# Combine stage of a two-block transformer kernel: 128-column sums of squares, an earlier fourth turn and ones products in waits; expert choice: last softmax ahead of the one-hots

## The diff under test

In the combine stage the weights of the sums of squares become 128 columns wide instead of two (only two columns of the result are read), the fourth row tile is turned after half of the first pair's sums, and VectorE adds only half of the first pair before it sums the fourth row tile. Products of ones with ones (`keep_going`) into an unused bank are put after the experts' last product (18), at the start of the combine stage (26), and after its first two turns (4 each).

In the expert choice the subtraction ahead of each exponential goes before the one-hots; for the last tile the softmax is finished before the last reduction of the one-hots. ScalarE's last loop of four batches is written out, so that the last exponential stands after the third of them. The dots and gathers are due earlier. In the tail the dots stand between the one-hots of a batch instead of behind them, and the count of 0 to 127 is loaded once, in the choice stage.

```diff
                     down(s)
+                keep_going(k, 7, 18)
...
-        weights, gain = sb("mid_weights", [P, KC, 2]), sb("mid_gain", [P, KC])
+        weights, gain = diagonal[:].rearrange("p a t n -> p (a t) n"), sb("mid_gain", [P, KC])
...
-                def sums(i):
-                    for c in range(KC):
+                def sums(i, chunks=range(KC)):
+                    for c in chunks:
                         pe.wait_ge(*squared.at(i * KC + c + 1))
                         for j in range(2):
-                            mm = nc.tensor.matmul(k.psum[:, sum_banks[j], 2 * i:2 * i + 2], square[:, c % 4, j * P:(j + 1) * P], weights[:, c],
+                            mm = nc.tensor.matmul(k.psum[:, sum_banks[j], i * P:(i + 1) * P], square[:, c % 4, j * P:(j + 1) * P], weights[:, c],
                                                   start=c == 0, stop=c == KC - 1)
...
+                keep_going(k, 7, 26)
                 for t in range(3):
                     turn(t)
-                sums(0)
+                    if t < 2:
+                        keep_going(k, 7, 4)
+                sums(0, range(KC // 2))
                 turn(3)
+                sums(0, range(KC // 2, KC))
                 sums(1)
...
                 for t in range(3):
                     sum_rows(t)
-                add(0)
+                add(0, range(KC // 2))
                 sum_rows(3)
-                add(1)
+                add(0, range(KC // 2, KC))
+                add(1, range(KC))
...
-                    due = 0 if b < 8 else 4 + (b - 8) * (EARLY_DOTS - 4) // (early_batches - 13)
+                    due = 0 if b < 8 else 4 + (b - 8) * (EARLY_DOTS - 4) // (early_batches - 16)
...
-                        while dots < min(EARLY_DOTS, (calls - 5) * EARLY_DOTS // 36):
+                        while dots < min(EARLY_DOTS, (calls - 5) * EARLY_DOTS // 33):
...
                     if t >= 1:
                         finish(t - 1)
+                        dve.wait_ge(ready, 3 * t)
+                    nc.vector.tensor_tensor(expo[:], best[:], best[:, :, 0:1].broadcast_to([P, H, K]), ALU.subtract).then_inc(ready, 1)
...
-                        step(nc.vector.tensor_reduce(picked[:, s, t % 2], hot[:], AX.X, ALU.add))
-
+                        if t == TT - 1 and s == 1:
+                            finish(t)
+                        nc.vector.tensor_reduce(picked[:, s, t % 2], hot[:], AX.X, ALU.add).then_inc(ready if s == 1 else step.sem, 1)
...
-                    nc.vector.tensor_tensor(expo[:], best[:], best[:, :, 0:1].broadcast_to([P, H, K]), ALU.subtract).then_inc(ready, 1)
-                finish(TT - 1)
...
+                for b in range(SLOTS * last_loop, SLOTS * (last_loop + 1)):
+                    hidden_scalar(k, act, b, b)
+                    if b % SLOTS == SLOTS - 2:
+                        exp(TT - 1)
+                for t in range(TT - 2, TT):
+                    copy(t)
...
-    dots_behind = (2, 2, 2, 2, 2, 2, 3, 3)
+    dots_within = (2, 2, 3, 3, 2, 2, 2, 2)
...
-            sp.dma_start(iota[:], k.d["iota"]).then_inc(loaded, 16)
...
-                    for blk, part, at in steps_behind(r) + (steps_within(r + 1) if r + 1 < body else []):
+                    started, due = g + r > 0, dots + dots_within[r]
+                    for i, (blk, part, at) in enumerate(steps_behind(r) + (steps_within(r + 1) if r + 1 < body else [])):
                         hot_rows(2 * steps * g + at)
+                        if (started or i > 0) and dots < due:
+                            row_dot(k, dve, dots, k.x_rows)
+                            dots += 1
```

More of the change, by code:

```diff
@@ L1782, in combine_projection_stage @@
         square, diagonal = sb("rows_square", [P, 4, PAIR]), sb("mid_diagonal", [P, 2, TT, P])
-        weights, gain = sb("mid_weights", [P, KC, 2]), sb("mid_gain", [P, KC])
+        weights, gain = diagonal[:].rearrange("p a t n -> p (a t) n"), sb("mid_gain", [P, KC])
         root, factor, mean, both = (sb(f"mid_{n}", [P, TT]) for n in ("root", "factor", "mean", "both"))
         by_bank = lambda part: part[:].rearrange("p (i j) -> p j i", j=2)
-        total = k.psum[:, sum_banks[0]:sum_banks[1] + 1, 0:4].rearrange("p j (i s) -> p j i s", s=2)
+        total = k.psum[:, sum_banks[0]:sum_banks[1] + 1, 0:PAIR].rearrange("p j (i n) -> p j i n", n=P)[:, :, :, 0:2]
         with nc.Block(no_gpsimd_drain=True) as block:
@@ L1862, in sum_rows, with add @@
                                                    ALU.mult, ALU.add).then_inc(summed.sem, 1)
-                def add(i):
+                def add(i, chunks):
                     dve.wait_ge(*turned.at(2 * (i + 1)))
-                    for c in range(KC):
+                    for c in chunks:
                         part = k.x[:, c, i * PAIR:(i + 1) * PAIR]
@@ L1869, in add @@
                                                        part, ALU.mult, ALU.add).then_inc(added.sem, 1)
-                step(nc.vector.memset(weights[:, :, 0], 1.0))
+                step(nc.vector.memset(weights, 1.0))
                 nc.vector.tensor_tensor(weights[:, :, 1], gain_final, gain_final, ALU.mult).then_inc(at_vector, 1)
@@ L2343, in mix_query_stage @@
     k.acts, k.pairs = late(tail, "hid_acts", [P, 2, 2, DENSE]), late(tail, "pairs", [P, 3, DENSE])
+    k.iota = late(tail, "iota", [P, P])
     k.rows, k.row_hid, k.row_gate = late(tail, "rows", [P, ROW_SLOTS, D]), late(tail, "row_hid", [P, PAIRS]), late(tail, "row_gate", [P, PAIRS])
@@ L2680, in sb @@
             return scope.enter_context(nc.sbuf_tensor(name, shape, dt))
-        ramp = sb("choice_ramp", [P, K])
+        ramp = k.iota[:, 0:K]
         top, index_u, index = sb("sub_top", [P, 2 * H, K]), sb("sub_index_u", [P, 2 * H, K], U32), sb("sub_index", [P, 2 * H, K])
@@ L2692, in _ @@
             def _(sp):
-                sp.dma_start(ramp[:], k.d["iota"][:, 0:K]).then_inc(loaded, 16)
+                sp.dma_start(k.iota[:], k.d["iota"]).then_inc(loaded, 16)
                 for i in range(2):
@@ L2776, in _ @@
                         step(nc.vector.tensor_tensor(hot[:], place_f[:].unsqueeze(2).broadcast_to([P, PAIRS, K]),
-                                                     ramp[:].unsqueeze(1).broadcast_to([P, PAIRS, K]), ALU.is_equal))
+                                                     ramp.unsqueeze(1).broadcast_to([P, PAIRS, K]), ALU.is_equal))
                         between(t)
@@ L2782, in _ @@
                         between(t)
-                        step(nc.vector.tensor_reduce(picked[:, s, t % 2], hot[:], AX.X, ALU.add))
+                        if t == TT - 1 and s == 1:
+                            finish(t)
+                        nc.vector.tensor_reduce(picked[:, s, t % 2], hot[:], AX.X, ALU.add).then_inc(ready if s == 1 else step.sem, 1)
+                        if s == 0:
+                            step.n += 1
                     if t == 0:
+                        dve.wait_ge(ready, 2)
                         step(nc.vector.scalar_tensor_tensor(place_f[:], picked[:, 0, 0], float(PEER_KEYS), picked[:, 1, 0], ALU.mult, ALU.add))
                         nc.vector.tensor_scalar(k.row_index[:], place_f[:], 1.0, None, ALU.mult).then_inc(k.row_read.sem, 1)
-                    nc.vector.tensor_tensor(expo[:], best[:], best[:, :, 0:1].broadcast_to([P, H, K]), ALU.subtract).then_inc(ready, 1)
-                finish(TT - 1)
                 while dots < EARLY_DOTS:
@@ L2796, in exp @@
                 def exp(t):
-                    act.wait_ge(ready, 2 * t + 1)
+                    act.wait_ge(ready, 3 * t + 1)
                     nc.scalar.activation(expo[:], expo[:], ACT.Exp).then_inc(exped, 1)
@@ L2810, in _ @@
                                          ACT.Copy).then_inc(x_copied.sem, 1)
+                last_loop = CHOICE_LOOPS[TT] - 1
                 for t in range(TT):
-                    with act.Fori(CHOICE_LOOPS[t], CHOICE_LOOPS[t + 1]) as g:
+                    with act.Fori(CHOICE_LOOPS[t], min(CHOICE_LOOPS[t + 1], last_loop)) as g:
                         for r in range(SLOTS):
                             hidden_scalar(k, act, SLOTS * g + r, r)
-                    exp(t)
-                    if t >= 2:
+                    if t < TT - 1:
+                        exp(t)
+                    if t == TT - 2:
                         copy(t - 1)
-                copy(TT - 1)
+                for b in range(SLOTS * last_loop, SLOTS * (last_loop + 1)):
[4 more added lines that the diff above has]
+                    copy(t)
             @block.tensor
@@ L2822, in turn @@
                 def turn(t):
-                    pe.wait_ge(ready, 2 * t + 2)
+                    pe.wait_ge(ready, 3 * t + 3)
                     if t >= 3:
@@ L2851, in peer_tail_stage @@
     hot, used, copied, row_gelu = (k.sem(f"gates_{s}") for s in ("hot", "used", "copied", "row_gelu"))
-    loaded, earlier_loads = stage_loads(k, 1 + KC // 2)
+    loaded, earlier_loads = stage_loads(k, KC // 2)
```

(9 more changed lines are left out.)

## The program it belongs to

```python
# end of block 1: mixture of experts, two experts per token, then a norm
x = x + gate_f * hierarchical_moe(h, ...)
x = rms_norm(x, g_final)
# start of block 2: a norm again, then the projections
h = modulate(rmsnorm(x, g_pre_mix[l]), sh1, sc1)
...
# end of block 2: product-key memory ("peer")
q = rmsnorm((xt @ w_query).reshape(T, PEER_HEADS, 2, PEER_PK_DIM))
s = jnp.einsum('thpd,pnd->thpn', q, sub_keys)
s1, i1 = lax.top_k(s[:, :, 0], PEER_TOPK)
s2, i2 = lax.top_k(s[:, :, 1], PEER_TOPK)
cand = (s1[..., :, None] + s2[..., None, :]).reshape(T, PEER_HEADS, n_cand)
best, pos = lax.top_k(cand, PEER_TOPK)
eidx = jnp.take_along_axis(cidx, pos, axis=-1)
gate = jax.nn.softmax(best, axis=-1)
act = gelu(einsum('td,thkd->thk', xb, u_tab[ib])) * gb
out = einsum('thk,thkd->td', act, v_tab[ib])
```

## The kernel as it stood

| | before |
|---|---|
| time, median of 3 runs (lowest to highest) | 2849.2 us (2843.31 to 2850.67) |
| the profiled execution's own time | 2853.84 us |
| its span | 2851.7 us |
| mean granted TensorE clock, share of full speed | 0.954 |
| TensorE busy | 2648.4 us (93%) |
| VectorE busy | 1807.2 us (63%) |
| ScalarE busy | 1073.9 us (38%) |
| GpSimd busy | 930.1 us (33%) |

### Its profile

How to read it: one execution, slowest core, us unless ns; L and a number is a source line. 1 busy time by engine, 2 the same in 40 slices (tenths; PEclk the granted TensorE clock), 3 DMA queues, 4 the chain that set the end, 5 groups by cost and what they waited for, 6 DMA issues and landing times. The chain is left out here.

```text
span 2851.7 us, 36581 instructions
## 1 busy us (share of the span) xinstructions
PE 2648.4 (93%) x13853; PEld 2154.9 (76%) x13857; DVE 1807.2 (63%) x3177; ACT 1073.9 (38%) x1724; POOL 930.1 (33%) x468
## 2 busy tenths in 40 slices
PE   7997996889889999999897999999999989999999
PEld 4776772333367878878785899999999978888887
DVE  6968443111140628529754099998888967888888
ACT  3325732222232332137633233334555533333333
POOL 0011121222213431021142347887223233444442
PEclk8996997999979999999998999999999999999999
DMA  7830046999633345300222136877588799999995
GB/s 314 330 118 1 1 156 256 396 421 358 262 133 128 123 160 201 133 30 1 110 98 84 66 137 237 286 275 260 195 292 315 297 392 366 374 386 383 386 386 217
DMA packets 135609, 646.25 MB, mean 227 GB/s; under 512 B 21680, under 2 KB 22576, under 8 KB 91184
## 3 DMA queue, kind: packets, MB, share of 16 engines
q1 hardware_dynamic: 86512, 483.81, 45.1%
q0 software_dynamic: 48384, 158.38, 14.9%
q10 hardware_dynamic: 576, 2.27, 0.2%
HBM read 620.26 MB, written 75.50 MB: 244 GB/s over the span
## 5 line engine op out<-in xcount | busy, mean ns | idle before, releaser
L195 PE MATMUL psum<-h_hi,w_hi 128*128 128x384 f32 (+1 forms) x1808 | 665.7, 368 | 25.5 <-DVE h_lo L570 7.0
L197 PE MATMUL psum<-h_hi,w_lo 128*128 128x384 f32 (+1 forms) x1808 | 652.9, 361 | 0.0
L196 PE MATMUL psum<-h_lo,w_hi 128*128 128x384 f32 (+1 forms) x1808 | 652.6, 361 | 0.0
L176 POOL TENSOR_TENSOR w_lo<-ring,w_hi 128x2048 fp32r<-128x2048 f32 x46 | 214.9, 4673 | 743.3 <-ACT w_hi L169 558.5
L195 PEld LDWEIGHTS psum<-h_hi,w_hi 128*128 128x128 f32 x1808 | 342.7, 190 | 61.4 <-issue 23.3
L197 PEld LDWEIGHTS psum<-h_hi,w_lo 128*128 128x128 f32 x1808 | 342.1, 189 | 34.2
L196 PEld LDWEIGHTS psum<-h_lo,w_hi 128*128 128x128 f32 x1808 | 342.6, 189 | 32.4 <-issue 1.9
L2550 ACT ACTIVATE w_hi<-ring 128x2048 fp32r<-128x2048 f32 x127 | 242.5, 1909 | 219.8 <-PE psum L197 197.1
L195 PE MATMUL psum<-w_hi,a_hi 128*128 128x512 f32 x768 | 301.5, 393 | 12.5 <-DVE w_lo L2558 8.8
L196 PE MATMUL psum<-w_lo,a_hi 128*128 128x512 f32 x768 | 300.4, 391 | 0.0
L197 PE MATMUL psum<-w_hi,a_lo 128*128 128x512 f32 x768 | 300.2, 391 | 0.0
(11 more groups left out here) (493 smaller groups left out, 4582.4 us busy)
## 6 DMA issues: line engine op xcount, KB each, us to landing
ring<-in_weights SPq DMA_DIRECT2D x199, 1024.0 KB, 6.8
w_expert_in<-in_experts_in SPq DMA_DIRECT2D x32, 2048.0 KB, 12.0
hid_dram<-hid_acts SPq DMA_DIRECT2D x64, 384.0 KB
gates_dram<-block_gates SPq DMA_DIRECT2D x24, 1024.0 KB
hid_tiles<-hid_dram SPq DMA_DIRECT2D x64, 384.0 KB
gate_tiles<-gates_dram SPq DMA_DIRECT2D x15, 1536.0 KB, 12.3
o<-in_ada_later SPq DMA_DIRECT2D x16, 1024.0 KB, 6.3
w_expert_down<-in_experts_down SPq DMA_DIRECT2D x16, 1024.0 KB
```

Of the source, the lines that this page charges most:

```text
L176: eng.tensor_tensor(lo, slot(k, n), hi.bitcast(F32), ALU.subtract).then_inc(k.w_ready, 1)
L195: k.nc.tensor.matmul(out, hi, x_hi, start=start, stop=False)
L196: k.nc.tensor.matmul(out, hi, x_lo, start=False, stop=False)
L197: return k.nc.tensor.matmul(out, lo, x_hi, start=False, stop=stop)
```

## Forecast, written ahead of the run

TensorE was taken to bound the kernel almost everywhere, with gains where it waits: 12 us in the combine stage, 4 us at the choice's end, 1 us for the tail's clock and 1 us for dots, 18 us: 2831 us (2819 to 2842).

## On the chip

Run time stayed within half a per cent, down by 0.42%.

The changed kernel takes 2834.49 us, the median of 7 runs (2831.10 to 2842.18), against 2848.14 us for the kernel before (7 runs, 2843.04 to 2854.40). The ratio is 0.9958 with a 95% interval of 0.9944 to 0.9972, so the change gives some 8 to 16 us.

A forecast was written before the change was run, and what follows sets the result against it.

The forecast's parts named there:

- The ones products: Combine stage: they fill TensorE's wait and keep its clock up; sums and fourth turn shrink to about 8 us, gain 8 us.
- strongest case against a gain: Combine stage: ones end too early, clock falls, 64 wide sums take 16 us instead of 13.8; about 2851 us in all.
- The earlier fourth turn: Combine stage: lets VectorE's adds and ScalarE's squares run beside the sums and turn; counted within the same 8 us.
- The spreading products: Combine stage, behind the sums: these products gain about 1 us.
- The first projections at full clock: Behind the combine stage's sums: 20 us at 0.83 of full clock would run at full clock, about 3 us gained.
- The end of the choice: End of expert choice: VectorE's reordered work saves half of TensorE's 7.73 us wait, 4 us.
- The clock at the start of the tail: Start of the tail: a shorter gap ahead of it leaves TensorE's clock higher, 1 us.
- The dots between the one-hots: Tail: placing the dots between the one-hots should give about 1 us.

## Looking back

### Why the prediction was right in its total, and where its reasons were not

The prediction was 2831 us (2819 to 2842), and 2834.49 us was measured. Its largest term came out in size, but for a cause that it did not name, and of the 18 us that it added up the traces show 14.9: the first projections, the end of the choice and the clock of the tail came to some 6 us less than forecast, the dots to 2.9 us more. So the nearness of the total is in part luck.

**The ones products were to fill the wait of 12.6 us ahead of the first turn and keep the clock up, and so shorten the sums: 8 us. Size right, cause wrong.** In the combine stage the stretch from the first turn (the first row tile made feature-major) to the end of the second sums fell from 23.9 to 16.2 us. But without any ones product the changed kernel took 2832.72 us, and with the ones alone added to the kernel before, the stretch from the first turn to the first projection product stayed at 30.8 us, where it had been 30.9. The main cause of the measured gain is the width of the sums of squares. With only their weights widened from 2 to 128 columns, the kernel took 0.9964 of the time before (0.9950 to 0.9979), and the stretch up to the first projection fell to 25.2 us; the whole change brings it to 22.2. The traces show what happens. TensorE runs at one of two levels, 1.2 or 2.4 GHz. In the kernel before, it issued two-column sums back to back for 6.8 and 7.0 us, and the granted clock stayed at 0.50. With ones products ahead of two-column sums it came to them at 1.00 and fell to 0.50 within 0.8 and 1.2 us of the first (two kernels). With 128-column sums in the same place it held at 1.00 with the ones, and without them rose from 0.50 to 1.00 after some 2.2 us (two kernels). Whether short waits of 0.6 and 0.9 us just ahead of the two-column sums had a part in the fall, no run tells; with the wide sums they did no harm. The Trainium skill (TensorE: Matmul & The Clock Gate, Part 1, "What's actually happening") says that a monitor switches the clock between two levels by how busy TensorE has lately been. The two levels agree with the rows here. The profile's busy time, though, does not go with the level: TensorE was busy 6.00 of 6.00 us in the window in which the clock fell, 0.58 on average, and as fully in one in which it stood at 1.00. So a fall of the clock has to be read from the granted clock and not from the busy time.

**The sums' width stood in the prediction only as a cost.** Its strongest case against a gain was that 64 sums of 128 columns at 0.25 us each would take 16 us instead of 13.8 us. Widened alone, the 64 took 8.7 us (4.84 + 3.84), since the clock rose while the first of them ran.

**The earlier fourth turn** was counted in the same 8 us. With wide sums and no ones it took the stretch up to the first projection from 25.2 to 22.9 us, 2.3 us: the wait of 1.02 us ahead of the second sums is gone, and the spreading products behind the sums took 1.39 instead of 2.07 us. With two-column sums and the ones it took the stretch only from 30.8 to 29.3 us, 1.5 us: there TensorE's own chain of sums, at half clock and busy throughout, is the limit.

**The spreading products (factors spread over the partitions), 1 us: right.** Eight took 1.16 us instead of 2.07.

**The first projections at full clock, 3 us: missed.** Their first 7 us still ran at 0.62 on average, and from the first of them to the next spreading products it was 13.5 us, where it had been 13.8. The prediction took the clock to hold through two gaps of 2.4 us behind the sums, in which TensorE waits for VectorE, and it did not. With both gaps filled with ones the clock stayed at 1.00 and the projections up to the token rows took 44.9 instead of 47.4 us, so the term was sized well, for a thing that the change does not do. That filling was longer than the gaps and gave its gain back; a shorter one was not tried.

**The end of the choice, half of the wait of 7.73 us: 2.3 us instead of 4.** TensorE's wait for VectorE at the end of the expert choice fell to 0.47 us. The last subtraction, which took 3.89 us at the end, took 0.29 us ahead of the one-hots. In the trace of before it ended at 1998.08 us, just behind a GpSimd instruction over 1993.41 to 1997.94 us. The Trainium skill (SBUF — State Buffer, "SBUF: two separate sides") says that VectorE instructions with two inputs there and GpSimd instructions that read there share a pair of ports, which one of them holds for a whole instruction. These rows agree. In the changed kernel it is the gates' product, 2.26 us, that ends behind GpSimd (1973.90 against 1973.75 us), which hides under the last batch. What the prediction left out is the stage's end: a stage begins when all engines have left the one before. TensorE is through with the stage 7.6 us earlier relative to its own last hidden product (1.4 us behind it instead of 9.0), and then waits 6.58 us, because GpSimd's last low part runs until 1981.88 us. It was to be seen ahead of the change: in the trace of before, GpSimd's last low part ended only 2.3 us ahead of TensorE's last product (1997.94 against 2000.27 us), so with GpSimd's work where it was, about 2.3 us was all that a shorter wait could give. From the last hidden product of the choice to the first of the tail it was 10.5 to 10.6 us in the three traced kernels with the old choice and 8.3 us in all five with the new one. That GpSimd is the last is read from the traces; no run moved its work.

**The clock at the start of the tail, 1 us: none.** TensorE's gap ahead of it is still 6.58 us, after 7.73 us before. Behind it the products of the tail take 0.52 us each, the time at half clock, for 4.3 us, where it had been 2.4 us.

**The dots between the one-hots, 1 us: 3.9 us.** The tail became 1.9 us shorter, and 2.0 us more came at the start of the output products, where the first of two waits is gone since VectorE waits less for gathered rows (6.0 us instead of 25.2 from the start of the tail on). The other wait grew by as much, from 8.8 to 12.4 us; what is saved is the time at half clock behind the first, 10.0 us for 36 products where 36 took 8.4 ahead of it. These sizes scatter. From the first hidden product of the tail to the end of the wait in the output products it was 329.1 to 330.4 us in the three traced kernels with the old choice and tail and 324.4 to 327.2 us in the five with the new ones. TensorE's waits for one-hots, 8.2 us before and 4.5 us after, were 6.0 to 8.2 us in the three and 4.5 us in four of the five, but 8.5 us in the other. With the combine stage as before, the new choice and tail took 0.9986 of the time (0.9975 to 0.9997). No run took the dots apart from the rest, so what they bring alone is not shown.

### What to carry to other kernels

Where TensorE's own chain is the limit, read the granted clock of the stretch beside the width of its products: widening very narrow products, with extra columns that nobody reads, cost almost nothing here and gave the clock back to the turn and the sums behind them. Ones products in a wait are worth nothing if what follows lets the clock fall again; look at the work behind the wait first. A wait at the end of a stage is worth only what lies between the end of the waiting engine's work and the end of the next engine to leave the stage, so look for that engine before the wait is counted as a gain.

### What the runs showed of the hardware that was not expected

At half clock a product of two columns takes TensorE nearly as long as one of 128: 32 sums of two columns took 6.99 us, 0.22 us each, and eight turns of 128 columns 1.97 us, 0.25 us each. So the width of the sums was nearly free by itself, and it changed what the clock did: 48 sums of 128 columns took 5.52 us at full clock, 0.12 us each.

In the four traced kernels with ones products ahead of the turns, the second turn began 3.35 to 3.56 us after the first, because the second row tile landed later. In the four without, it was 2.26 to 2.49 us. The loads of the first two row tiles landed 6.5 us after their issue with ones and 5.9 us without, in the two kernels of each kind that were read for it. With the ones the sums began 8.0 to 8.2 us after the first turn, without them 7.3 to 7.5 us after it. That takes back much of what the ones give: with 128-column sums and the earlier turn, it was 8.2 us from the first of the sums to the end of the last with the ones, and 9.2 us without. Adding the ones alone to the kernel before moved the second turn from 2.26 to 3.35 us behind the first, so they are the cause; by what way was not tried and stays open.
